# A hybrid attention encoder layer on eight cores: late weights cast into scratch memory, scratch laid out by token tile, and a few steps moved earlier

## The chip, the cores and the metric

The kernel runs on all 8 cores of one Trainium2 chip. Every core runs the same program on its own 4096 tokens and its own copy of the weights; nothing is exchanged between cores. The metric is the device time in microseconds (us) of the slowest core, lower is better. On each core five engines work at once, each through its own list of instructions in program order: TensorE (PE), VectorE (DVE), ScalarE (ACT), GpSimd (POOL) and SyncE (SP). Transfers are started from SP or from POOL and run on the core's 16 DMA engines; in this program all transfers that cast from f32 to bf16 are started from POOL (queue q0 in the profile), nearly all others from SP (queue q1).

## The reference

One encoder layer on `x` of shape (tokens, 1024):

```
h    = rms_norm(x) * g_mix
proj = h @ w_in                     # q_A k_A v_A | q_B k_B v_B | q_M | 3 x 1024 gate logits
o_A  = windowed attention, 8 heads of 64, +-128 keys, ALiBi, sink logit, QK-norm
o_B  = dilated attention, 3 groups of 4 heads of 128 with stride 1, 4, 16, combined by their denominators
o_M  = attention into 256 memory tokens (their k, v from rms_norm(mem) @ w_mem_kv)
z    = sum over the 3 branches of sigmoid(gate_b) * (o_b @ w_branch_b)
x    = x + z @ w_out
y    = x + relu(rms_norm(x) @ w_up)^2 @ w_down
```

`w_in` is 1024x8960, `w_branch` 3x512x1024, `w_out` 1024x1024, `w_up` 1024x4096, `w_down` 4096x1024, all f32 in memory; the matmuls take bf16.

## The kernel before

The 4096 tokens are 8 token tiles of 512 (`TT`, `NTT`). What one stage hands to a later one goes through scratch tensors in device memory: q and k of the branches, `VB` (v of branch B), `GT` (gates), `OT` (branch outputs), `H2T` (the normalised input of the MLP), each laid out as [channel block, 128, 4096 tokens], so that one token tile is rows of 512 tokens (1 KB). A helper adds the waits on semaphores; buffers are placed by hand (`place`), and a buffer that lies where an older one lay waits for the older one's last readers. An engine's order is the order in which the Python code emits.

The stages, with their times in the profile shown below:

1. **Projections** (to 667 us). 304 units, each 8 matmuls of 128x512 (L423), a mean of squares by a ones matmul (L466), Ln and Exp on ACT, one scaling on DVE (L486) and a store. The first 104 units go token tile by token tile, 13 each; between them the next tile of x is normalised: squares on ACT, `n_scale` on POOL, `n_trans` (8 transposes on PE into one bank, L353, evicted by DVE into `hT`, L361). The other 200 go through weight blocks with all 8 tiles each. w_in is loaded in blocks of 1 MB (as bf16) into three slots; `done_w` starts the next load of a slot after its last use. Outputs wait for their store in a ring of six 128 KB buffers (`sst`) or in two 1 MB buffers (`stg`), one for each row of 8 units.
2. **Branch A**, then **branch M** (667 to 1018 us). `run_attention` steps through items (scores, Exp, mask, two steps later the product with v). A `Pump` hands out fillers between the items by a fixed rate: here the 96 units of v of branch B.
3. **Branch B** (1018 to 1553 us). 176 items in two halves of the sequence; the fillers are the 192 gate units (`f_gate`: 8 matmuls L609, tanh on ACT L619, a scaling on DVE L622, a store into `GT`). The pump is set to finish 8 items before the end. Sums of numerators and denominators are kept in SBUF (`Nacc`, `Dacc`); per 512 tokens `b_final` takes Ln and Exp of the denominators, multiplies (L930) and stores to `OT`. In the late gates the branch weights and w_out are loaded (`p3_weights`).
4. **Merge** (1553 to 1894 us). For each tile, eight `merge_step`s (3x4 matmuls L1168, three products with the gates on DVE, two sums on POOL L1174, L1176, into `zT`) and four `wa_step`s (16 matmuls with w_out L1188, residual, norm) with `wb_step` (transposes, L1218) and `y_store`. The merge steps of tile t+1 lie between the `wa_step`s of tile t; those of tile 0 come ahead of everything. SP issues, in this order with the steps, the loads of x (five buffers, each reused after its `y_store` has landed), of the gates (six buffers) and of `OT`. POOL loads w_up in three pieces at tiles 1 to 3, the fourth and w_down at the end of the stage; each is a cast from f32.
5. **MLP** (1938 us to the end). For each tile 32x8 matmuls with w_up (L1334), square of relu, 64x4 with w_down (L1349), residual. `p4_hload` loads a tile of `H2T`.

Of the kernel before, what the change touches and what calls it, by code (L numbers as in the profile page):

```python
# [13 lines left out]
NT = 4096  # L14
D = 1024
# [164 lines left out]
def build_program():  # L180
# [26 lines left out]
    GT = dt_s("sGT", [24, 128, NT])  # L207
    VB = dt_s("sVB", [3, NT, 512])
    OT = dt_s("sOT", [12, 128, NT])
    H2T = dt_s("sH2T", [8, 128, NT])  # L210

    with ExitStack() as es:
# [387 lines left out]
        def f_gate(k, c, t):  # L600
# [12 lines left out]
            if k < 4 and c == 3 and t == NTT - 1:  # L613
# [30 lines left out]
        def p3_weights(i):  # L644
            lst, k, src, nm = (wbr, i, w_br_d, "wbr") if i < 3 else (wout, i - 3, w_out_d, "wout")
            lst[k] = place("%s%d" % (nm, k), [128, 4, D], BF16, 2 + 8 * i)
            cx.dma(pool, lst[k][1], lst[k][0][:], src[512 * k:512 * (k + 1), :].rearrange("(kc p) n -> p kc n", p=128),
                   writes=[lst[k][1]])
# [813 lines left out]
```

How the kernel before makes its waits and increments, by code:

```python
    def _wait(self, e, tok):  # L110
        sem, val, owner = tok
        if owner is e and e.name == "pe":
            return
        if e.waited.get(sem.key, 0) >= val:
            return
        e.h.wait_ge(sem.h, val)
        e.waited[sem.key] = val
# [28 lines left out]
    def op(self, e, fn, reads=(), writes=()):  # L146
        self._deps(e, reads, writes)
        inst = fn(e.h)
        e.count += 1
        inst.then_inc(e.sem.h, 1)
        tok = (e.sem, e.count, e)
        self._commit(tok, reads, writes)
        return tok
# [1 line left out]
    def dma(self, e, via, out, in_, reads=(), writes=(), part=False):  # L155
        slot = self._buf_slot(via)
        if part:
            assert via.w is not None and via.w[0] is slot.sem and not via.r and list(writes) == [via]
            self._deps(e, reads, ())
        else:
            self._deps(e, reads, writes)
        inst = e.h.dma_start(out=out, in_=in_)
        slot.count += 16
        inst.then_inc(slot.sem.h, 16)
        tok = (slot.sem, slot.count, None)
        self._commit(tok, reads, writes)
        return tok
```

## Time and profile before

| | |
|---|---|
| three runs | 2834.55, 2837.32, 3059.33 us (median 2837.32) |
| profiled execution, its own time | 2829.22 us |
| its span on the slowest core (core 5) | 2828.2 us; the eight cores 2812.4 to 2828.2 us |
| granted TensorE clock, mean of a core | 0.964 to 0.969 |
| PE, DVE, ACT, POOL busy (share of the span) | 2556.6 (90%), 1390.6 (49%), 1258.8 (45%), 379.4 us (13%) |
| DMA | 339 MB, mean 120 GB/s; q1 33.2% and q0 10.0% of 16 engines' span |

The profiled execution is one more run beside the three, 8.1 us under their median. "Busy" is time in which an engine had an instruction in work; a busy PE may still run at half its clock, which the granted clock tells (1.00 is full speed). A chain of waits is followed back from the last instruction: each piece is what the next one waited for.

### The profile page before, as it was taken

The numbers are of one execution on the slowest core, as the hardware profiler recorded it, in microseconds if no ns is written. First come the engines' busy times: TensorE is split into PE (matmuls) and PEld (weight loads), VectorE is DVE, ScalarE is ACT, GpSimd is POOL, SyncE is SP. The second block draws the span as 40 slices with busy tenths as digits, with TensorE's granted clock in tenths as the row PEclk, the third lists the DMA queues.
The fourth block names the chain that finished last, engine by engine and source line by source line (L and its number), as shares of the span: only waits on it lengthen the run. The fifth ranks groups of instructions, "written<-read, shape, count | busy, mean of one in ns | idle before, by whom it ended". The sixth has DMA issues, their size and how long they took to land.

```text
span 2828.2 us, 44304 instructions; the slowest of 8 cores (2812.4 to 2828.2 us)
## 1 busy us (share of the span) xinstructions
PE 2556.6 (90%) x13780; PEld 1238.6 (44%) x13780; DVE 1390.6 (49%) x2213; ACT 1258.8 (45%) x2190; POOL 379.4 (13%) x307
## 2 busy tenths in 40 slices
PE   5777999999999979988995897975999999999999
PEld 3333444444444335544553343432444444444444
DVE  4555568877777435655665564752132231231221
ACT  4555677777777756566566121331021121120220
POOL 2111000000000001332234554530000000000000
PEclk9999999999999989999998898997999999999999
DMA  6335333253223367646793899999012012012010
GB/s 146 96 110 131 83 85 91 75 149 86 75 72 98 116 192 201 169 145 186 192 220 104 235 244 248 281 224 197 23 53 75 23 52 75 16 60 75 8 53 30
DMA packets 285974, 339.04 MB, mean 120 GB/s; under 512 B 37040, under 2 KB 247216, under 8 KB 283184
## 3 DMA queue, kind: packets, MB, share of 16 engines
q1 hardware_dynamic: 253920, 293.73, 33.2%
q0 software_dynamic: 31824, 42.47, 10.0%
q8 instruction: 117, 1.92, 0.3%
q14 instruction: 113, 0.93, 0.1%
HBM read 251.72 MB, written 126.88 MB: 134 GB/s over the span
## 4 chain that ended last, share of the span: by engine, by line
PE 79%; DMA 6%; DVE 5%; ACT 4%; issue 4%; SPq 1%; POOL 1%; DVEq 0%; ACTq 0%; POOLq 0%
PE p_b L423 16%; PE p_b L1334 16%; PE p_b L1349 16%; PE p_b L609 10%; PE p_b L588 6%; PE p_b L736 4%; PE p_b L1168 4%; PE p_b L1188 3%; PE p_b L698 3%; DMA y<-t_xr 2%; PE p_b L466 2%; DMA t_h2Tt<-sH2T 2%; SPq L163 1%; ACT t_lnb L470 1%; DVE t_PT L726 1%
## 5 line engine op out<-in xcount | busy, mean ns | idle before, releaser
L423 PE MATMUL p_b<-t_hT,t_wt 128*128 128x512 bf16 x2112 | 511.5, 388 | 22.5 <-DVE t_hT L361 16.5
L1334 PE MATMUL p_b<-t_h2Tt,t_wup 128*128 128x512 bf16 x2048 | 445.2, 380 | 44.1 <-DMA t_h2Tt<-sH2T 44.1
L1338 ACT ACTIVATE t_rl<-p_b 128x512 f32<-128x512 f32 x256 | 152.9, 597 | 719.6 <-PE p_b L1334 717.3
L1349 PE MATMUL p_b<-t_wdn,t_upT 128*128 128x512 bf16 x2048 | 443.3, 379 | 0.0
L609 PE MATMUL p_b<-t_hT,t_wt 128*128 128x512 bf16 x1536 | 367.0, 385 | 13.0 <-ACT t_tgb L619 10.4
L1339 DVE TENSOR_TENSOR t_upT<-t_rl 128x512 bf16<-128x512 f32 x256 | 177.2, 692 | 315.2 <-ACT t_rl L1338 315.2
L423 PEld LDWEIGHTS p_b<-t_hT,t_wt 128*128 128x128 bf16 x2112 | 208.0, 99 | 274.8 <-issue 42.9
L1334 PEld LDWEIGHTS p_b<-t_h2Tt,t_wup 128*128 128x128 bf16 x2048 | 200.7, 98 | 286.6 <-issue 46.4
L1349 PEld LDWEIGHTS p_b<-t_wdn,t_upT 128*128 128x128 bf16 x2048 | 200.4, 98 | 241.6
L1354 DVE TENSOR_TENSOR t_x<-p_b,t_x 128x512 f32<-128x512 f32 x64 | 44.3, 692 | 391.9 <-PE p_b L1349 391.9
L609 PEld LDWEIGHTS p_b<-t_hT,t_wt 128*128 128x128 bf16 x1536 | 144.5, 99 | 161.6 <-issue 24.5
L619 ACT ACTIVATE t_tgb<-p_b,t_par 128x512 f32<-128x512 f32 x192 | 132.2, 689 | 171.1 <-PE p_b L609 93.2
L468 ACT ACTIVATE t_lnb<-p_b 128x512 f32<-128x512 f32 x268 | 159.3, 594 | 96.4 <-PE p_b L466 92.2
L588 PE MATMUL p_b<-t_wt,t_hT 128*128 128x512 bf16 x768 | 183.1, 382 | 0.0
L470 ACT ACTIVATE t_lnb<-t_lnb 128x512 f32<-128x512 f32 x268 | 169.0, 631 | 24.7
L622 DVE TENSOR_SCALAR t_gob<-t_tgb 128x512 bf16<-128x512 f32 x192 | 89.3, 467 | 179.9 <-ACT t_tgb L619 175.6
L1168 PE MATMUL p_b<-t_oT,t_wbr 128*128 128x512 bf16 x672 | 155.9, 390 | 21.1 <-DVE t_tb L1172 21.0
L486 DVE SCALAR_TENSOR_TENSOR t_stg<-p_b,t_par,t_lnb 128x512 bf16<-128x512 f32 x128 | 141.4, 1105 | 40.3 <-ACT t_lnb L470 40.2
L486 DVE SCALAR_TENSOR_TENSOR t_sst<-p_b,t_par,t_lnb 128x512 bf16<-128x512 f32 x136 | 101.7, 748 | 106.7 <-ACT t_lnb L470 106.1
L1195 ACT ACTIVATE t_sqj<-t_xr 128x1024 bf16<-128x1024 f32 x32 | 33.8, 1057 | 252.8 <-DVE t_xr L1192 252.8
L1172 DVE TENSOR_TENSOR t_tb<-p_b,t_gR 128x512 f32<-128x512 f32 x168 | 114.0, 690 | 61.6 <-DMA t_gR<-sGT 32.1
L443 ACT ACTIVATE t_sqb<-p_b 128x512 bf16<-128x512 f32 x134 | 80.0, 597 | 103.3 <-PE p_b L423 101.1
(111 smaller groups left out, 3105.5 us busy)
## 6 DMA issues: line engine op xcount, KB each, us to landing
sGT<-t_gob SPq DMA_DIRECT2D x192, 128.0 KB, 4.7
t_gR<-sGT SPq DMA_DIRECT2D x56, 384.0 KB, 11.7
t_wt<-w_in POOLq DMA_DIRECT2D x17, 1024.0 KB, 11.8
t_xt<-x SPq DMA_DIRECT2D x32, 512.0 KB, 6.7
t_xr<-x SPq DMA_DIRECT2D x32, 512.0 KB, 10.4
y<-t_xr SPq DMA_DIRECT2D x32, 512.0 KB, 13.1
t_x<-y SPq DMA_DIRECT2D x32, 512.0 KB, 5.9
y<-t_x SPq DMA_DIRECT2D x32, 512.0 KB, 2.6
```

The source lines that it names most:

```text
L423: i = h.matmul(a[:, :], lhsT=w[:, kc, u["wcol"]:u["wcol"] + 128], rhs=rhs[:, kc, :], start=(kc == 0), stop=(kc == 7))
L468: cx.op(act, lambda h: h.activation(out=l[:], in_=sp_[:, :], func=AF.Ln, scale=1.0 / u["hd"], bias=EPS), reads=[bsp], writes=[bl])
L470: cx.op(act, lambda h: h.activation(out=l[:], in_=l[:], func=AF.Exp, scale=-0.5), reads=[bl], writes=[bl])
L486: cx.op(dve, lambda h: h.scalar_tensor_tensor(out=o_ap, in0=a_ap, scalar=par[:, gcol:gcol + 1], in1=l_ap, op0=ALU.mult, op1=ALU.mult), rea ...
L588: ins = h.matmul(a[:, :], lhsT=hT[t][:, kc, s * 128:s * 128 + 128], rhs=w[:, kc, :], start=(kc == 0), stop=(kc == 7))
L609: ins = h.matmul(a[:, :], lhsT=w[:, kc, 128 * c:128 * c + 128], rhs=hT[t][:, kc, :], start=(kc == 0), stop=(kc == 7))
L619: cx.op(act, lambda h: h.activation(out=th[:], in_=a[:, :], func=AF.Tanh, scale=0.5, bias=par[:, P_HALFB + j:P_HALFB + j + 1]), reads=[ba, ...
L1168: ins = h.matmul(Y[:, :], lhsT=wbr[b][0][:, j, dc * 128:(dc + 1) * 128], rhs=o_[:, b * 4 + j, :], start=(j == 0), stop=(j == 3))
L1334: ins = h.matmul(U[:, :], lhsT=wu[:, kc, c % 8 * 128:c % 8 * 128 + 128], rhs=hT_[:, kc, :], start=(kc == 0), stop=(kc == 7))
L1338: cx.op(act, lambda h: h.activation(out=r_[:], in_=U[:, :], func=AF.Relu), reads=[bU], writes=[br])
L1339: cx.op(dve, lambda h: h.tensor_tensor(out=uo, in0=r_[:], in1=r_[:], op=ALU.mult), reads=[br], writes=[bu])
L1349: ins = h.matmul(A[:, :], lhsT=upT[q][0][:, c % 4, s * 128:(s + 1) * 128], rhs=wdn[q][0][:, c % 4, half * 512:(half + 1) * 512], start=(c ...
```

## The change

Six things change. (1) Fifteen transfers from POOL, spread over the projections, cast w_branch, w_out, w_up and w_down into four new bf16 scratch tensors, laid out as the later loads want them; these loads then read the scratch without a cast. (2) `GT`, `OT` and `H2T` are laid out by token tile, so that a load of a tile reads 3 KB, 12 KB and 8 KB in one piece for each partition. (3) The loads for branch B's first two tiles and its mask tables are issued 12 items before the end of branch M (`b_prologue`); v of branch B is projected in the order of groups 2, 1, 0. (4) The merge steps of tile 0, with their loads (`p3_first`), become the last fillers of branch B; the pump is set to end 2 items before the end. (5) A gate's scaling on DVE is emitted one gate or one step later than its tanh. (6) Smaller moves: the norm of the next x tile comes one or two units earlier; `b_final` has empty steps between its parts; `H2T` of tile 0 is loaded at the end of tile 6 of the merge; buffers are placed elsewhere.

```diff
-    GT = dt_s("sGT", [24, 128, NT])
+    GT = dt_s("sGT", [NTT, 8, 128, 3, TT])
     VB = dt_s("sVB", [3, NT, 512])
-    OT = dt_s("sOT", [12, 128, NT])
-    H2T = dt_s("sH2T", [8, 128, NT])
+    OT = dt_s("sOT", [NTT, 128, 12, TT])
+    WBRS = dt_s("sWBR", [3, 128, 4, D])
+    WOUTS = dt_s("sWOUT", [2, 128, 4, D])
+    WUPS = dt_s("sWUP", [4, 128, 8, 1024])
+    WDNS = dt_s("sWDN", [8, 128, 4, D])
+    H2T = dt_s("sH2T", [NTT, 128, 8, TT])
...
+        casts = []
+        for nm, n, scr, srcs, bs in (
+                ("br", 3, WBRS, [w_br_d[512 * i:512 * (i + 1), :] for i in range(3)], b_wbrs),
+                ("out", 2, WOUTS, [w_out_d[512 * i:512 * (i + 1), :] for i in range(2)], b_wouts),
+                ("up", 4, WUPS, [w_up_d[:, 1024 * i:1024 * (i + 1)] for i in range(4)], b_wups),
+                ("dn", 8, WDNS, [w_dn_d[512 * i:512 * (i + 1), :] for i in range(8)], b_wdns)):
+            for i in range(n):
+                casts.append(lambda i=i, scr=scr, src=srcs[i], b=bs: cx.dma(
+                    pool, b, scr[i], src.rearrange("(kc p) n -> p kc n", p=128), writes=[b], part=i > 0))
...
-                us[5 + i]["after"].append(lambda j=j: n_scale(j))
-                us[7 + i]["after"].append(lambda j=j: n_trans(j))
-            us[4]["after"].append(lambda js=js: n_rstd(js[0], js[-1] + 1))
+                us[4 + i]["after"].append(lambda j=j: n_scale(j))
+                us[5 + i]["after"].append(lambda j=j: n_trans(j))
+            us[3]["after"].append(lambda js=js: n_rstd(js[0], js[-1] + 1))
...
+            if ui >= 132 and ui % 8 == 4 and casts:
+                casts.pop(0)()
...
-            cx.op(dve, lambda h: h.tensor_scalar(out=go[:], in0=th[:], scalar1=0.5, scalar2=0.5,
-                                                 op0=ALU.mult, op1=ALU.add), reads=[bth], writes=[bgo])
-            g_late.append(lambda: cx.dma(sp, bgo, GT[j][:, t * TT:(t + 1) * TT], go[:], reads=[bgo],
+            g_mid.append(lambda: cx.op(dve, lambda h: h.tensor_scalar(out=go[:], in0=th[:], scalar1=0.5, scalar2=0.5,
+                                                                      op0=ALU.mult, op1=ALU.add),
+                                       reads=[bth], writes=[bgo]))
+            g_late.append(lambda: cx.dma(sp, bgo, GT[t, j % 8, :, j // 8, :], go[:], reads=[bgo],
                                          writes=[b_GT[j][t]]))
-            while len(g_late) > 2:
+            while len(g_mid) > 1:
+                g_mid.pop(0)()
...
-        v_units = [(lambda g=g, t=t, s=s: f_v(g, t, s)) for g in range(3) for t in range(NTT) for s in range(4)]
+        g_mid, g_late = [], []
+
+        v_units = [(lambda g=g, t=t, s=s: f_v(g, t, s)) for g in (2, 1, 0) for t in range(NTT) for s in range(4)]
...
+            lst, k, scr, b = (wbr, i, WBRS, b_wbrs) if i < 3 else (wout, i - 3, WOUTS, b_wouts)
+            lst[k] = place("w3_%d" % i, [128, 4, D], BF16, 2 + 8 * i)
+            cx.dma(pool, lst[k][1], lst[k][0][:], scr[k], reads=[b], writes=[lst[k][1]])
...
+                while g_mid:
+                    g_mid.pop(0)()
...
+        def b_prologue():
+            nonlocal WBt, b_wbt, WOt, b_wot, WSt, b_wst
+            WBt, b_wbt = place("WBt", [128, 8, 512], BF16, 146)
+            WOt, b_wot = place("WOt", [128, 4, 128], BF16, 154)
+            WSt, b_wst = place("WSt", [128, 2, 4, 64], BF16, 155)
+            for i in range(2):
+                ring_slot(i)
+                load_pair(i, 2 * i, 0)
+            cx.dma(sp, b_wot, WOt[:], wo_d[:, :, :], writes=[b_wot])
+            cx.dma(sp, b_wst, WSt[:], ws_d[:, :, :, :], writes=[b_wst])
+            cx.dma(sp, b_wbt, WBt[:], wb_d[:, :, :], writes=[b_wbt])
...
-            return f1, f2, f3, lambda: None, f4
+            return f1, none, f2, none, f3, none, f4
...
+        hook.setdefault(len(items) - 12, []).append(b_prologue)
...
-        gpump = Pump(g_units, len(halves[0][0]) + len(halves[1][0]) - 8)
...
+        def p3_first():
+
+            gring[:] = [place("gF%d" % i, [128, 3, TT], BF16, 42 + 3 * i) for i in range(4)]
+            tb[:], b_tb[:] = zip(*[place("tbF%d" % i, [128, TT], F32, 54 + 2 * i) for i in range(3)])
+            zT[0] = place("zF", [128, 8, TT], BF16, 60)
+            oTt[0] = place("oF", [128, 12, TT], BF16, 68)
+            p3_o_load(0, 0)
+            for dc in range(4):
+                p3_g_load(0, dc)
...
-            cx.dma(sp, bg, g_[:], GT[dc:24:8, :, t * TT:(t + 1) * TT].rearrange("c p t -> p c t"),
+            cx.dma(sp, bg, g_[:], GT[t, dc],
...
-            cx.dma(pool, wup[q][1], wup[q][0][:], w_up_d[:, 1024 * q:1024 * (q + 1)].rearrange("(kc p) n -> p kc n", p=128),
-                   writes=[wup[q][1]])
+            cx.dma(pool, wup[q][1], wup[q][0][:], WUPS[q], reads=[b_wups], writes=[wup[q][1]])
...
+        n_b = len(halves[0][0]) + len(halves[1][0])
+        g_units += [p3_first, none, none]
         for dc in range(8):
-            p3_g_load(0, dc)
+            g_units.append(lambda dc=dc: (merge_step(0, dc), p3_g_load(0, dc + 4) if dc < 4 else None))
+        gpump = Pump(g_units, n_b - 2)
...
+        xr[:], b_xr[:] = zip(*[place("xr%d" % i, [128, D], F32, 156 + 4 * i) for i in range(NXR)])
         for j in range(3):
             p3_x_load(j)
-        for dc in range(2):
-            merge_step(0, dc)
-        NG3 = 6
+        oTt[2] = place("oT1", [128, 12, TT], BF16, 120)
+        p3_o_load(1, 2)
         gring[:] = [place("gR%d" % i, [128, 3, TT], BF16, 90 + 3 * i) for i in range(NG3)]
         gn[0] = 0
+        for dc in range(NG3):
+            p3_g_load(1, dc)
...
+                h2Tt.append(place("h2Tt0", [128, 8, TT], BF16, 146))
+                p4_hload(0)
```

POOL's list in the projections, from the load of w_in's block for kb1 on; `t_wt_55` to `57` are the three slots of w_in. Before:

```order
L163 DMA t_wt_56<-w_in 128x8x512
L163 DMA t_wt_57<-w_in 128x8x512
L163 DMA t_wt_55<-w_in 128x8x512
L163 DMA t_wt_56<-w_in 128x8x512
L163 DMA t_wt_57<-w_in 128x8x512
```

Now (`sWBR`, `sWOUT`, `sWUP`, `sWDN` are the new scratch tensors):

```order
L163 DMA t_wt_56<-w_in 128x8x512
L163 DMA sWBR<-w_branch 512x1x1024 x2
L163 DMA t_wt_57<-w_in 128x8x512
L163 DMA sWBR<-w_branch 512x1x1024
L163 DMA sWOUT<-w_out 512x1x1024 x2
L163 DMA sWUP<-w_up 1024x1x1024
L163 DMA t_wt_55<-w_in 128x8x512
L163 DMA sWUP<-w_up 1024x1x1024 x3
L163 DMA sWDN<-w_down 512x1x1024
L163 DMA t_wt_56<-w_in 128x8x512
L163 DMA sWDN<-w_down 512x1x1024 x4
L163 DMA t_wt_57<-w_in 128x8x512
```

The casts wait for nothing of their own, so each group starts as soon as the load ahead of it has been issued, and the next load of w_in is queued behind it.

PE's list at the end of the second token tile of the projections (`t_hT_48`), where the next tile (`t_hT_49`) is transposed; `t_xn` are the two buffers that POOL's scaling writes. Before:

```order
L466 MATMUL p_b<-t_sqb_60,t_onesblk 128x512
L353 MATMUL p_b<-t_ident,t_xn_82 128x128 x8
L423 MATMUL p_b<-t_hT_48,t_wt_57 128x512 x8
L466 MATMUL p_b<-t_sqb_58,t_onesblk 128x512
L353 MATMUL p_b<-t_ident,t_xn_83 128x128 x8
L423 MATMUL p_b<-t_hT_48,t_wt_57 128x512 x8
L466 MATMUL p_b<-t_sqb_59,t_ones_45 128x512
L353 MATMUL p_b<-t_ident,t_xn_82 128x128 x8
L423 MATMUL p_b<-t_hT_48,t_wt_57 128x512 x8
L466 MATMUL p_b<-t_sqb_60,t_ones_45 128x512
L353 MATMUL p_b<-t_ident,t_xn_83 128x128 x8
L423 MATMUL p_b<-t_hT_49,t_wt_55 128x512 x8
```

Now (line numbers are those of the changed file, 16 higher here):

```order
L369 MATMUL p_b<-t_ident,t_xn_83 128x128 x8
L439 MATMUL p_b<-t_hT_48,t_wt_57 128x512 x8
L482 MATMUL p_b<-t_sqb_60,t_onesblk 128x512
L369 MATMUL p_b<-t_ident,t_xn_82 128x128 x8
L439 MATMUL p_b<-t_hT_48,t_wt_57 128x512 x8
L482 MATMUL p_b<-t_sqb_58,t_onesblk 128x512
L369 MATMUL p_b<-t_ident,t_xn_83 128x128 x8
L439 MATMUL p_b<-t_hT_48,t_wt_57 128x512 x8
L482 MATMUL p_b<-t_sqb_59,t_ones_45 128x512
L439 MATMUL p_b<-t_hT_48,t_wt_57 128x512 x8
L482 MATMUL p_b<-t_sqb_60,t_ones_45 128x512
L439 MATMUL p_b<-t_hT_49,t_wt_55 128x512 x8
```

The last transposes lie two units of 8 matmuls ahead of the first matmul that reads the new tile, where they lay directly ahead of it.

PE's list at the end of branch B; `t_vsl` and `t_ones` mark an item's products, `t_qtb` its scores, `t_oF` is the tile of `OT` that the merge steps of tile 0 read. Before, from the last item on:

```order
L736 MATMUL p_b<-t_PB_12433,t_vsl_12428 128x128
L736 MATMUL p_b<-t_PB_12433,t_ones_45 128x128
L736 MATMUL p_b<-t_PB_12433,t_vsl_12428 128x128
L736 MATMUL p_b<-t_PB_12433,t_ones_45 128x128
L1168 MATMUL p_b<-t_oF,t_wbr_18074 128x512 x4
L1168 MATMUL p_b<-t_oF,t_wbr_18394 128x512 x4
L1168 MATMUL p_b<-t_oF,t_wbr_18705 128x512 x4
```

Now, three items behind the last gate unit (the first of the eight merge steps):

```order
L762 MATMUL p_b<-t_PB_12480,t_ones_45 128x128
L724 MATMUL p_b<-t_qtb_12260,t_ksl_12258 128x256
L724 MATMUL p_b<-t_qtb_12260,t_ksl_12258 128x128 x2
L1197 MATMUL p_b<-t_oF,t_w_0_17942 128x512 x4
L1197 MATMUL p_b<-t_oF,t_w_1_18247 128x512 x4
L1197 MATMUL p_b<-t_oF,t_w_2_18561 128x512 x4
L762 MATMUL p_b<-t_PB_12481,t_vsl_12259 128x256
L762 MATMUL p_b<-t_PB_12481,t_ones_45 128x256
L762 MATMUL p_b<-t_PB_12481,t_vsl_12259 128x128
```

The eight merge steps of tile 0 lie between the last items; behind the last item comes the first `wa_step` of tile 0. On SP the loads of `t_oF` and of four gate buffers are issued behind the last gate unit, ahead of the loads for the last tile of branch B.

## Rows read from the trace of the kernel before

**Rows 1.** Page, first line: the slowest core's span.

```profile
span 2828.2 us, 44304 instructions; the slowest of 8 cores (2812.4 to 2828.2 us)
```

**Rows 2.** Busy time by stretch: us, engines' busy us, granted clock, DMA share, GB/s.

```profile
24.00:295.00 271.00, 213.32 (x1231) 104.98 (x1232) 147.49 (x221) 149.65 (x270) 39.95 (x36) 0.92 0.43 112
295.00:667.00 372.00, 369.21 (x1705) 166.91 (x1704) 275.90 (x379) 275.95 (x469) 5.24 (x6) 1.00 0.34 94
...
1654.00:1760.00 106.00, 84.78 (x412) 38.52 (x409) 53.62 (x76) 24.36 (x45) 43.44 (x36) 0.90 0.95 245
1760.00:1894.00 134.00, 132.68 (x712) 63.72 (x712) 95.93 (x129) 43.30 (x80) 68.41 (x56) 0.99 0.91 263
1894.00:1945.00 51.00, 7.22 (x31) 3.17 (x32) 2.65 (x4) 3.90 (x7) 3.71 (x5) 0.56 1.06 220
```

**Rows 3.** Chain of waits, whole span: start us, us, what.

```profile
1018.45 8.99 DMA t_ksl<-sKB
...
1547.41 3.44 POOL t_Nacc L930 x2
1553.22 9.82 DMA t_oF<-sOT
...
1590.81 6.41 PE p_b L1188 x16
1597.21 7.77 PE p_b L1168 x36
...
1674.32 22.53 DMA y<-t_xr
...
1804.66 3.45 PE p_b L1188 x16
...
1840.98 3.45 PE p_b L1188 x16
...
1889.80 3.47 PE p_b L1188 x16
1894.79 42.86 DMA t_h2Tt<-sH2T
1937.78 7.03 PE p_b L1334 x24
```

**Rows 4.** DMA queues (packets, MB, share of 16 engines) and issues, 1894 to 1945 us.

```profile
q0 software_dynamic: 2813, 5.57, 71.0%
q1 hardware_dynamic: 2820, 5.64, 35.3%
...
t_h2Tt<-sH2T SPq DMA_DIRECT2D x1, 1024.0 KB, 42.9
```

**Rows 5.** The same, 1760 to 1894 us (merge, up to its last tile).

```profile
q1 hardware_dynamic: 21168, 33.22, 81.1%
```

**Rows 6.** The same, 1945 to 2828 us (MLP).

```profile
q1 hardware_dynamic: 17062, 40.19, 12.4%
```

**Rows 7.** The same, 295 to 667 us (projections).

```profile
q1 hardware_dynamic: 12528, 28.32, 21.2%
q0 software_dynamic: 6275, 6.32, 12.0%
...
sKB<-t_stg SPq DMA_DIRECT2D x8, 1024.0 KB, 3.9
```

**Rows 8.** PE's waits, 24 to 295 us: line, releaser: us, times, longest.

```profile
PE p_b L353 <- DVE t_hT L361: 20.6, 17, 1.9
PE p_b L423 <- DVE t_hT L361: 16.5, 8, 2.3
```

**Rows 9.** PE's waits, 1018 to 1553 us (branch B).

```profile
PE p_b L698 <- DMA t_ksl<-sKB: 19.1, 3, 15.0
```

**Rows 10.** Timeline of PE near the end of branch B: its last gate unit.

```profile
1517.80 1.89 PE L609 MATMUL p_b<-t_hT,t_wt 128*128 128x512 bf16 x8
```

**Rows 11.** Groups by line, shapes apart: busy us, mean ns, idle before.

```profile
L1174 POOL TENSOR_TENSOR t_tb<-t_tb,t_tb 128x512 f32<-128x512 f32 x64 | 81.2, 1269 | 147.6 <-DVE t_tb L1172 147.6
```

More of the change, by code:

```diff
@@ new lines, in build_program @@
+        items = []
+        hook = {}
+        for qt in range(NTT):
+            st_ = qt // 4
+            if qt + 1 < NTT:
+                hook.setdefault(len(items), []).append(lambda q=qt + 1: load_q(q))
+            for hh in range(4):
+                gi = grp[0]
+                grp[0] += 1
+                for j in range(2):
+                    items.append(dict(
+                        nq=TT, s_list=[(MKT[:, hh, 256 * st_ + 128 * j:256 * st_ + 128 * j + 128], qtm[qt % 2][:, hh, :], 0, 1)],
+                        kq_bufs=[b_mkt, b_qtm[qt % 2]], scale=sc_m, shift=-SHIFT_B, mask=None, mask_bufs=[],
+                        pv=[(bank[NB[gi % 2]][:, :], MV[:, 2 * st_ + j, hh * 128:hh * 128 + 128], 0, TT),
+                            (bank[DB_[gi % 2]][:, :], ones128[:], 0, TT)],
+                        starts=[j == 0, j == 0], stop=(j == 1), v_bufs=[b_mv, b_ones],
+                        out_bufs=[b_bank[NB[gi % 2]], b_bank[DB_[gi % 2]]], grp_id=gi, bank=gi % 2))
+                items[-1]["post"] = m_post(qt, hh, gi)
@@ new lines, in build_program @@
+        hook.setdefault(len(items) - 12, []).append(b_prologue)
+        run_attention(items, hook, vpump, [2, 3])
+        assert vpump.i == len(v_units)
+        run_later(True)
+        Nacc, b_nacc = place("Nacc", [128, 4, 2048], F32, 82, 16)
+        Dacc, b_dacc = place("Dacc", [128, 4, 2048], F32, 114, 16)
+        ring_slot(2)
+        set_pt("PB", 186)
+        rD, b_rD = zip(*[place("rD%d" % i, [128, 512], F32, 190 + 2 * i) for i in range(2)])
+        tgb, b_tgb = zip(*[place("tgb%d" % i, [128, TT], F32, 194 + 2 * i) for i in range(2)])
@@ L1092, in build_program @@
+        gob, b_gob = zip(*[place("gob%d" % i, [128, TT], BF16, 198 + i) for i in range(6)])
         for S2 in range(2):
@@ L1181, in wa_step @@
             x_, bx = xr[j % NXR], b_xr[j % NXR]
-            z_, bz = zT[t % 2]
+            z_, bz = zT[0 if t == 0 else 1 + t % 2]
             for half in range(2):
@@ new lines, in build_program @@
+        n0 = len(halves[0][0])
+        for k_, v_ in halves[1][1].items():
+            hook_all[n0 + k_] = v_
+        starts = sorted(hook_all)
+        hook2 = {}
+        for si, st in enumerate(starts):
+            if si < 2:
+                continue
+            at = (starts[si - RB + 1] + 3) if si >= RB else 0
+            assert at <= st
+            hook2.setdefault(at, []).extend(hook_all[st])
+        run_attention(allitems, hook2, gpump, [2, 3])
+        gpump.drain()
+        g_flush()
```

171 lines of the change are left out of this document (59 added, 112 removed).

## The prediction

> **What bounds the kernel now.** I read the page first: 2828.2 us of span [rows 1], PE busy 90% of it. So a gain can come only from stretches where PE waits or runs at half clock. Next, busy time by stretch [rows 2]. The reader is to see that the projections after 295 us leave PE 3 us of 372 idle, with the DMA engines a third busy, while in the merge the DMA share is 0.91 to 0.95, PE has 21 us of 106 idle at 1654 us, and 44 of 51 at 1894 us. Then the chain of waits [rows 3], to see what ended those waits: DMA pieces, at 1018 (first keys of branch B), at 1553 (`OT` for the first merge steps), at 1674 (one of two stretches in which SP waited for a store of y, with the gate loads queued behind it), and at 1894 (the MLP's first input, 42.86 us). The MLP from 1937.78 us to the end is PE at full clock; nothing in the change touches its steady part. Last, the DMA queues by stretch [rows 4 to 7], which price a megabyte.
>
> **What a megabyte costs.** Share times stretch over MB gives us of all 16 engines. SP's queue: 0.811 x 134 / 33.22 = 3.27 in the merge [rows 2, 5] and 0.124 x 883 / 40.19 = 2.72 in the MLP, where rows of 4 KB prevail [rows 6]. POOL's casts: 0.710 x 51 / 5.57 = 6.5 [rows 2, 4], and 0.120 x 372 / 6.32 = 7.06 in the projections [rows 2, 7].
>
> A token tile of the merge moves 3.15 MB of gates, 1.57 of `OT`, 2.10 of x, 2.10 of y and 1.05 of `H2T`: 9.97 MB, 32.6 us at 3.27. A piece of w_up (2.10 MB) adds 13.7 us at 6.5. Together 46.3, against a PE period of 36.3 us (1804.66 to 1840.98 [rows 3]). Ten us too many for each of the three tiles with w_up: 30 us. From the first merge step of tile 1 (1597.21) to the end of the last `wa_step` (1889.80 + 3.47) the trace has 296 us; seven periods less the first 3.45 us, plus the last tile's four steps at about 4.1, would be 267. The 29 us missing are those 30. So the weight casts stall the merge, and that is what the change takes away.
>
> **The change part by part**, against the profiled execution (2829.2 us, 8.1 under the median of the runs).
>
> Merge, steady part. Weights read as bf16 cost between 2.72 and 6.5 us for a MB; the new layouts put the tile between 2.72 and 3.27. Sum 27.1 + 5.7 = 32.8 at best, 32.6 + 5.7 = 38.3 if only the cast's cost goes. Against 36.3 the stall is 0 to 6 us over three tiles. I take 6, since x and y keep their old form: **-23**, bounds -29 and 0 (0 if the weights keep their price).
>
> Entry of the MLP. From 1893.3 to 1937.78 are 44.5 us. `H2T` tile 0 is now asked for a tile earlier, and the five w_down loads that filled q0 (71% [rows 4]) have no cast. What is late next would be w_up's fourth piece, needed 24/32 of a 55 us pass later, 2.10 MB. **-43**, bounds -44 and -35.
>
> Entry of the merge. From the end of branch B's last product (1547.41 + 3.44) to 1597.21 are 46.4 us: `OT`, then eight merge steps, then the first `wa_step` [rows 3]. Now the first `wa_step` has its input, and the first merge step of tile 1 waits for three tiles of x, its `OT` and one gate block, issued in this order: 3.5 MB, 9.6 us at 2.72, 11.6 at 3.27. I take 11.4: **-35**, bounds -38 and -24 (x and `OT` at twice the time).
>
> End of branch B. The eight merge steps took 27.8 us at the start of the merge (1563.04 to 1590.81), set by POOL: two sums of 1.27 us each [rows 11] and what lies between them, 3.5 us a step against 2.6 of PE. All of that moves with them: 96 matmuls, 24 products on DVE, 16 sums on POOL, and thirteen loads on SP, ahead of which SP waits for the last gate matmul (their buffers lie on its weights), with the last tile of branch B queued behind. From the last gate unit's end (1519.5 [rows 10]) to the last product (1550.85) there were 31.3 us, most of them idle on PE. Now: 9.8 for `OT` to land (as at 1553), 27.8 for the steps, some 5 for POOL's own sums of branch B between them, about 10 for the last block's Ln, Exp and product: 52.6, less 2 because gates now come a little denser. **+19**, bounds 0 (all in the idle time) and +35.
>
> Start of branch B. PE waited 15.0 us once for keys [rows 9]. The loads are now issued 12 items earlier; the 8.99 us of the transfer [rows 3] fit in. The masks come last on SP and may still be awaited: **-12**, bounds -15 and -4.
>
> Projections, first 104 units. PE waited 8 times, 16.5 us, for the next tile's last eviction [rows 8]; two units of PE work now lie in between. The 20.6 us on the single transpose bank stay. The granted clock was 0.92 over 271 us [rows 2], that is 22 us; I credit 5, as one kind of idle before the slow stretches goes. POOL's scaling has one unit less of lead; I charge 1.5. **-20**, bounds -38 (all of wait and clock) and +19 (each of 32 transposes late by the 1.1 us of a scaling, the old wait gone).
>
> The casts: 22.0 MB at 7.06 make 155 us of the DMA engines, in 372 us of which 0.34 is taken [rows 2, 7]; 245 are free. They are hidden by the PE-bound projections: **0**, bounds 0 and +30. On POOL nothing else waits there but w_in's loads; at most 7.3 MB (52 us) lie ahead of one, which is needed 62 us or more after its issue. That cover is gone if a cast in device memory costs over some 15 us for a MB; no transfer from memory to memory is in this trace.
>
> Gates in two halves, b_final's empty steps, order of v: 0, bounds -14 and +14, 2 us for each of seven blocks. In the full stretches of branch B PE has no gap for DVE to close, and a block's Exp comes later, directly ahead of the product that waits for it.
>
> Sum: -23 - 43 - 35 + 19 - 12 - 20 = **-114**, so 2715 for an execution like the profiled one; 8 more for the median: **2723 us**.
>
> **Rivals.** (a) The DMA engines still bound the merge: the bytes are the same but for the casts. For it: 0.91 even in the good stretch. Then the 23 stay and the first loads take 10 more: 2756. Against it: the price of the casts alone accounts for the stall. Chance 0.12. (b) The end of branch B becomes POOL's: sums, `Dacc`, the last products and masks in one line, and DVE's masks behind them, +25 over my term: 2748. Chance 0.08. (c) The casts slow the projections moderately, by 30: 2753. Chance 0.04.
>
> (d) Slower than before: the casts starve SP's stores. Each row of eight units ends in a 1 MB store from one of two buffers, which must land within the next row, 372/24 = 15.5 us; it took 3.9 [rows 7]. Beside casts at 71% of the engines a 1 MB load took 42.9 us [rows 4]. If stores took that, each row during the 155 us of casts, ten of them, would stall 27.4 us: +274, 2997. It cancels the gain from 27 us a store, and is 2% slower from 33. Against it: in that stretch q1 still moved 5.64 MB in 51 us, 110 GB/s, with other transfers ahead of the load; the projections need 28.32 MB in 372 us, 76 GB/s, and 1 MB at 110 GB/s is 9.5 us. Chance 0.04.
>
> The Trainium skill, "DMA: Bandwidth & Descriptors", section "Queues, rings and completion order", says that each DMA engine takes turns between the queues that have work, a packet at a time. By that rule a store of 3.9 us alone would take about 8 (an estimate from the rule and that row), and (d) would cost nothing; by the 42.9 us it would cost 274. No run here shows a store beside memory-to-memory casts.
>
> **Chances and range.** My forecast keeps 0.72, with its own range 2690 to 2755. (a), (b), (c) end at 2748 to 2756. All terms at their good ends together are unlikely; projections and clock at theirs give 2705, with branch B's end hidden 2686. At the bad side, (a) with half of (b) is 2768. Range **2685 to 2768**. About 2%, 57 us, is what I count as told from no change; the line is 2781. Above it lie (d), and combinations of the bad bounds (0.06). Faster 0.90, same 0.06, slower 0.04.
>
> **What would show it.** Right: no DMA piece over 12 us in the chain between the end of branch B and the MLP; a merge period of 36 to 38 us in tiles 1 to 3; the MLP starting near 1823 us; PE idle under 10 us in the 200 later units of the projections; the last gate unit some 50 us ahead of branch B's last product. Wrong: stores of `stg` landing after 15 us, waits of PE on w_in's blocks, a DMA share near 1 in the merge with SP waiting for y, or PE waiting for `t_xn` in the first units.

## The result, and the profile after

Four executions of the changed kernel took 2748.84, 2751.27, 3009.49 and 3062.79 us; in the last two cores 4 to 7 ran at a granted clock of 0.85 to 0.89, against 0.98 in the first two, and here and below kernels are compared without such executions. The ratio to the kernel before is 0.970, 95% interval [0.966, 0.974], **faster**. The profiled execution took 2751.27 us, 78 less than the 2829.2 of the one before. The forecast was 2723 with a range of 2685 to 2768: the two lower times lie in it, 26 and 28 us above the forecast; the median of all four, 2880, does not.

The page of the changed kernel, its span and the row of engines:

```profile
span 2750.2 us, 44208 instructions; the slowest of 8 cores (2722.0 to 2750.2 us)
PE 2539.0 (92%) x13780; PEld 1231.8 (45%) x13780; DVE 1407.3 (51%) x2213; ACT 1258.4 (46%) x2190; POOL 390.3 (14%) x324
```

Busy time by stage on its slowest core (1): the stretch, its length, busy us (and instructions) of PE, PEld, DVE, ACT, POOL, then granted clock, DMA share, GB/s. The stages are: first 104 projection units with the memory units; later 192 units; branch A, the memory branch and the way to branch B's first scores; branch B to its last gate product; its tail to the last product of `b_final`; the entry of the merge, up to the first merge step of tile 1; the merge; the entry of the MLP, up to its first down product; the rest.

```profile
0.00:262.00 262.00, 201.92 (x1259) 101.40 (x1260) 156.14 (x232) 156.55 (x288) 49.87 (x45) 0.99 0.55 132
262.00:667.00 405.00, 381.54 (x1732) 169.24 (x1729) 284.21 (x390) 282.80 (x480) 19.34 (x24) 0.99 0.90 144
667.00:1010.00 343.00, 307.25 (x1706) 152.00 (x1706) 209.43 (x448) 252.91 (x510) 1.75 (x2) 0.98 0.40 106
1010.00:1490.00 480.00, 451.75 (x3342) 258.46 (x3340) 298.51 (x509) 303.30 (x468) 127.69 (x97) 0.98 0.69 186
1490.00:1565.00 75.00, 39.80 (x229) 20.16 (x227) 41.26 (x53) 23.70 (x29) 44.34 (x33) 0.84 0.30 91
1565.00:1582.00 17.00, 0.00 (x0) 0.00 (x0) 1.38 (x2) 2.70 (x5) 0.28 (x1) 0.50 0.84 259
1582.00:1852.00 270.00, 269.08 (x1416) 128.49 (x1416) 191.50 (x258) 81.14 (x150) 144.37 (x119) 0.99 0.88 288
1852.00:1917.00 65.00, 58.53 (x268) 26.33 (x266) 24.77 (x35) 20.99 (x36) 2.64 (x5) 0.95 0.67 232
1917.00:2750.00 833.00, 829.16 (x3842) 375.72 (x3840) 200.13 (x290) 134.32 (x225) 0.00 (x0) 1.00 0.12 46
```

The second row and the fifth of the kernel before, between the same points of the program (core 5):

```profile
295.00:676.00 381.00, 374.42 (x1727) 168.98 (x1725) 283.15 (x388) 282.80 (x480) 6.11 (x7) 0.99 0.34 93
...
1520.00:1551.00 31.00, 10.41 (x87) 7.38 (x84) 17.07 (x24) 16.74 (x20) 15.48 (x12) 0.63 0.25 77
```

The reader is to see where PE still idles: 23 us in the later units, where it idled 7 before, at a DMA share that went from 0.34 to 0.90 (its work there also takes 7 us longer, 381.5 for 374.4); and 35 of 75 in the tail of branch B, where it idled 21 of 31. The table sets the stages (us, median of the eight cores' traces) beside the forecast's terms, which came from the slowest core.

| stage | before | after | difference | forecast |
|---|---|---|---|---|
| first 104 units, memory units | 289.4 | 262.1 | -27 | -20 |
| later units | 379.9 | 402.6 | **+23** | 0 |
| branch A, memory branch, start of B | 352.6 | 342.0 | -11 | -12 |
| branch B to the last gate | 490.2 | 476.4 | -14 | in the next |
| tail of branch B | 30.9 | 74.7 | **+44** | +19 |
| entry of the merge | 42.7 | 15.6 | -27 | -35 |
| merge | 296.5 | 268.8 | -28 | -23 |
| entry of the MLP to its first down product | 102.6 | 64.4 | -38 | -43 |
| rest of the MLP | 833.0 | 833.0 | 0 | 0 |

The chain of waits of the changed kernel (core 1: start us, us, what), its long DMA pieces and some pieces of the merge:

```profile
340.07 16.61 DMA sQM<-t_sst
357.60 20.45 DMA sQM<-t_sst
...
477.47 17.91 DMA sKB<-t_stg
995.03 10.07 DMA sOT<-t_oM
...
1499.59 9.38 DMA t_oF<-sOT
...
1569.56 12.74 DMA t_oT<-sOT
1582.44 10.80 PE p_b L1197 x36
...
1617.88 3.45 PE p_b L1217 x16
...
1654.20 3.45 PE p_b L1217 x16
...
1838.48 21.86 DMA t_xr<-x
1866.31 51.05 PE p_b L1384 x232
```

Stores of 128 KB stand in the chain of the projections with 17 and 20 us, where the chain of before had none [rows 3]. The merge runs at PE's period, 1654.20 - 1617.88 = 36.3 us, in the tiles that load w_up: the stall with the y stores [rows 3] is gone. At the end of the merge the chain goes through a load of x.

DMA of core 1, 262 to 667 us: two queues (packets, MB, share of 16 engines) and two stores (KB, median us to landing):

```profile
q0 software_dynamic: 18385, 29.44, 60.9%
q1 hardware_dynamic: 12528, 28.32, 28.7%
...
sKB<-t_stg SPq DMA_DIRECT2D x8, 1024.0 KB, 15.1
...
sQM<-t_sst SPq DMA_DIRECT2D x32, 128.0 KB, 12.6
```

Against [rows 7] POOL's queue has 23.1 MB more and 0.609 x 405 - 0.120 x 372 = 202 us more of the engines, 8.7 us a MB; SP's has the same bytes and 0.287 x 405 - 0.212 x 372 = 37 us more. The 1 MB store went from 3.9 to 15.1 us.

The stall is not where the engines are fullest. Two stretches of core 1: in the first the units store from the six 128 KB buffers, in the second mostly from the two of 1 MB.

```profile
268.00:400.00 132.00, 115.89 (x513) 49.76 (x512) 69.06 (x112) 83.82 (x143) 3.98 (x5) 0.97 0.88 126
400.00:520.00 120.00, 119.27 (x553) 53.88 (x552) 95.51 (x124) 90.12 (x154) 8.09 (x10) 1.00 0.99 151
```

DVE's waits for a small and a large store, 262 to 667 us (us in total, times, longest):

```profile
DVE t_sst L502 <- DMA sQM<-t_sst: 28.4, 14, 3.7
...
DVE t_stg L502 <- DMA sKB<-t_stg: 3.3, 2, 2.5
```

PE idles 16 of 132 us at a share of 0.88, and 0.7 of 120 at 0.99. A 128 KB store that lands after 12 to 20 us comes late for six buffers, which last six units, about 12 us; a 1 MB store that lands after 15 is just in time for the buffer of the row after next.

### The profile page after: what moved, and what is told of

Read it like the earlier page. It is cut to its first block, busy times and chain, and to the rows that moved or that the text cites. A ratio compares the mean times of both kernels' runs of the same rounds, so it can differ in the third digit from the quotient of the medians.

```text
span 2750.2 us, 44208 instructions; the slowest of 8 cores (2722.0 to 2750.2 us)
## 1 busy us (share of the span) xinstructions
PE 2539.0 (92%) x13780; PEld 1231.8 (45%) x13780; DVE 1407.3 (51%) x2213; ACT 1258.4 (46%) x2190; POOL 390.3 (14%) x324
## 4 chain that ended last, share of the span: by engine, by line
PE 80%; DMA 6%; issue 4%; DVE 4%; ACT 4%; POOL 1%; SPq 1%; DVEq 0%; ACTq 0%; POOLq 0%
PE p_b L1399 16%; PE p_b L1384 16%; PE p_b L439 12%; PE p_b L627 11%; PE p_b L1197 6%; PE p_b L606 6%; PE p_b L762 5%; PE p_b L1217 3%; PE p_b L724 3%; DMA sQM<-t_sst 2%; PE p_b L482 1%; ACT t_lnb L484 1%; DMA t_xr<-x 1%; DVE t_PT L752 1%; ACT t_lnb L486 1%
## 5 line engine op out<-in xcount | busy, mean ns | idle before, releaser
L1197 PE MATMUL p_b<-t_oT,t_w 128*128 128x512 bf16 x672 | 151.3, 384 | 23.4 <-DMA t_oT<-sOT 23.4
L1201 DVE TENSOR_TENSOR t_tb<-p_b,t_gR 128x512 f32<-128x512 f32 x168 | 115.8, 691 | 39.9 <-PE p_b L1197 33.5
L752 DVE TENSOR_TENSOR t_PB<-t_PB,t_WBt 128x384 bf16<-128x384 bf16 (+1 forms) x116 | 97.9, 844 | 59.9 <-ACT t_PB L742 59.8
L163 POOL DMA_DIRECT2D t_wt<-w_in x18 | 16.4, 911 | 753.6 <-PE p_b L482 399.3
```

Source lines behind the costliest of these rows:

```text
L1197: ins = h.matmul(Y[:, :], lhsT=wbr[b][0][:, j, dc * 128:(dc + 1) * 128], rhs=o_[:, b * 4 + j, :], start=(j == 0), stop=(j == 3))
```

## Experiments

All edits are made to the changed kernel unless said otherwise; stage times are medians over the eight cores of the profiled execution. The casts are 17 transfers (3 of w_branch, 2 of w_out, 4 of w_up, 8 of w_down), not the fifteen of the description above. Where the text counts experiments it goes by the order in which they were planned: first the casts released one at a time, second all in branch A, third the merge steps back, fourth the down weights later, fifth the norms alone, sixth the casts thin, seventh the six sum tiles, eighth three edits together, ninth the first loads in the tail.

### The casts: released one at a time

```
-            if ui >= 132 and ui % 8 == 4 and casts:
-                casts.pop(0)()
+                casts.pop(0)(b_bank[acc_of(ui - 1)].w)
```

(the argument is the matmul that the transfer now waits for; the lines that pass it on are left out)

> All of the change, but each of the 17 casts also waits until the projection product two units back is done, so that one is released every 8 units (about 15 us) instead of 2 to 4 at once behind each weight load. Theory 1 (the casts come in bursts, in which SP's stores of projection rows land 15 to 20 us after their issue in place of 3.9, the six store buffers run out, and VectorE and then TensorE wait): the later 200 projection units shrink from 401 us to about 388, the whole to about 2739. Rival (the total of 64 MB that the casts move is what costs, however it is spread over these units): 401 stays within 4 us, the whole stays at 2751.

Later units 397.7 (402.6 with the change as it is), five executions of 2738.62 to 2767.79 us, median 2743.28. The bursts are 5 of the 23 us; the rest stayed. POOL's queue on its core 0, 261 to 663 us:

```profile
q0 software_dynamic: 18194, 29.25, 62.2%
```

Two of DVE's waits there (releaser: us in total, times, longest):

```profile
DVE t_stg L508 <- DMA sQB<-t_stg: 16.0, 2, 14.0
DVE t_sst L508 <- DMA sQM<-t_sst: 11.6, 6, 4.4
```

The engines are as full as before. DVE waits less for the small stores (28.4 us on core 1 of the change), but now 14 us at once for a 1 MB store: the casts, at one per 15 us, make a queue that only ends after the last one. Neither number came out, and the rival's, at most 4 us, was the nearer.

### The casts: all in branch A

The pop in the projections is taken out; branch A gets a hook every 11 items:

```
+        for k in range(17):
+            hook.setdefault(4 + 11 * k, []).append(lambda: casts.pop(0)(b_bank[2].w))
```

> All of the change, but the 17 casts are released one by one, every 11 items of branch A, where the DMA engines are 30 to 40% busy in the profile, none in the projections. Theory 1 (casts delay the stores of the projections): the later 200 units go back to 378 us (-23), branch A with the memory branch lengthens by 0 to 6, the whole is 2728 to 2734. Rival (the 23 us of the later units have another cause than the casts): no change in the later units, whole 2751. Second rival (the casts cost the same wherever they run): the later units -23, branch A +20, whole about 2748.

The later units are back at 379.9: the casts, and they alone, cost the 23 us there. But branch A to the start of B went from 342.0 to 386.0, and the kernel is slower than the change, 2769 to 2773 us: both theory 1's figure and the second rival's were too low. One stretch by busy time (core 0, columns as above):

```profile
644.00:800.00 156.00, 123.55 (x664) 61.77 (x665) 85.62 (x193) 91.89 (x190) 6.89 (x9) 0.88 0.97 144
```

Three pieces of its chain of waits:

```profile
720.52 20.45 DMA t_qtz<-sQA
...
746.09 40.29 DMA sVB<-t_vst
...
800.65 24.81 DMA t_qtz<-sQA
```

A DMA share of 0.97, and a store of 0.5 MB that takes 40 us. Branch A looked empty at a mean share of 0.3 to 0.4, but pieces of 1 and 2 MB, one in 17 us on average, filled it locally.

### The casts: thin

21 pieces of 1 MB, 12 in the later units, 9 in branch A (the lines that cut w_up's pieces in two are left out):

```
+            if ui >= 120 and ui % 16 == 8 and len(casts) > 9:
+                casts.pop(0)(b_bank[acc_of(ui - 1)].w)
...
+        for k in range(len(casts)):
+            hook.setdefault(4 + 21 * k, []).append(lambda: casts.pop(0)(b_bank[2].w))
```

> All of the change, with the casts cut into 21 pieces of 1 MB of result, each released by TensorE's progress: 12 in the later 200 projection units, one every 16 units (30 us), 9 in branch A, one every 21 items (27 us). Theory 5 (the DMA engines are full: the casts of 21 MB at about 9 us for a MB, beside 28 MB of stores and loads, fill 0.93 of the later 402 us, and stores wait in line wherever that is so): with the share at about 0.7 in both stretches the later units take 384 us or less (404 with the change as it is), branch A and the memory branch up to the first scores of branch B 343 to 350 (343), the whole 2730 to 2738. Rival (each cast costs a fixed delay of TensorE, 1 us or more, wherever it runs): the later units 392, branch A +10 to +20, whole 2745 to 2755.

Later units 379.9, branch A to B 343.1 (342.0), 2726.1 to 2728.4 us: the whole 23 us came back, and next to nothing was paid elsewhere. Theory 5 held. The size of the pieces, their spacing and the number in each stage changed together; which of them does it was not tried apart. The two stretches by busy time (core 0):

```profile
263.00:644.00 381.00, 374.78 (x1728) 169.18 (x1726) 283.18 (x388) 282.14 (x480) 15.08 (x19) 0.99 0.62 127
644.00:892.00 248.00, 222.72 (x1336) 116.37 (x1336) 172.77 (x392) 183.52 (x382) 7.30 (x10) 0.99 0.60 124
```

Its DMA, a store of 263 to 644 us, then POOL's queue and a store of 644 to 892 us:

```profile
sQM<-t_sst SPq DMA_DIRECT2D x32, 128.0 KB, 4.5
...
q0 software_dynamic: 6768, 11.47, 34.2%
...
sVB<-t_vst SPq DMA_DIRECT2D x18, 512.0 KB, 3.2
```

At a share of 0.6 these stores land in 3 to 5 us, the 1 MB ones in 7. With the 1.78 MB and 6.0% that q0 has in branch A without casts, a cast costs (0.342 x 248 - 0.060 x 245) / (11.47 - 1.78) = 7.2 us a MB there, near the forecast's 7.06, against 8.7 where they crowd. In the later units, with 19.63 MB and 39.4% on that queue, it is (0.394 x 381 - 0.120 x 372) / (19.63 - 6.32) = 7.9.

### The norms alone, on the kernel before

```
-                us[5 + i]["after"].append(lambda j=j: n_scale(j))
-                us[7 + i]["after"].append(lambda j=j: n_trans(j))
-            us[4]["after"].append(lambda js=js: n_rstd(js[0], js[-1] + 1))
+                us[4 + i]["after"].append(lambda j=j: n_scale(j))
+                us[5 + i]["after"].append(lambda j=j: n_trans(j))
+            us[3]["after"].append(lambda js=js: n_rstd(js[0], js[-1] + 1))
```

> The kernel before, with one part of the change alone: the next tile's normalization and transposes one to two units earlier in the first 104 units. Theory 4 (TensorE's waits for the next tile's transposes, 17 us, were also what kept the granted clock at 0.89 to 0.94 there, so that the earlier order gives back waits and clock): the first 104 units with the memory units end at 262 us in place of 288 to 296 on the eight cores, granted clock 0.97 or more in 40 to 220 us, the whole about 2808. Rival (the forecast's sum: only 20 us, 5 of them clock): end at 269 to 275, clock 0.93 to 0.95, whole 2815 to 2818. Rival (the gain came with other parts of the change): no difference.

First units 261.7 (289.4 before), 2806 to 2816 us, ratio 0.988 [0.981, 0.995]. Core 0, two stretches:

```profile
40.00:100.00 60.00, 48.91 (x309) 24.20 (x308) 36.98 (x56) 37.65 (x68) 10.37 (x10) 0.97 0.39 113
100.00:160.00 60.00, 49.18 (x323) 24.79 (x322) 37.51 (x57) 38.27 (x70) 9.63 (x9) 1.00 0.37 115
```

The end is theory 4's, and the clock is 0.97 to 1.00 where it was 0.92 [rows 2], a mean of stretches at 2.4 and at 1.2 GHz. The wait on the next tile's evictions, 16.5 us [rows 8], is 1.5 in the changed kernel. Waits and clock came back together; that the waits held the clock down is not shown, for the clock does not follow from the order for certain: in the next experiment core 0 had 0.79 to 0.81 from 40 to 288 us with the same order, and it and core 1 ended these units at 287 to 288 us.

### The merge steps back at the start of the merge

```
-        g_units += [p3_first, none, none]
-        for dc in range(8):
-            g_units.append(lambda dc=dc: (merge_step(0, dc), ...
-        gpump = Pump(g_units, n_b - 2)
+        gpump = Pump(g_units, n_b - 8)
```

and behind branch B the loads and steps in the order of before, in the new layouts.

> All of the change, but the eight merge steps of tile 0 stand at the start of the merge again, with the eight gate buffers, six tb tiles and four product banks of before, and the gates are spread up to eight items before the end of branch B. Theory 2 (the steps as filler ran as a chain of 5 us each through three tb tiles, and earned nothing): last gate to last product of branch B back from 67 us to about 31, the stretch from there to the first merge step of tile 1 from 17 to about 42 (21 us of products and the wait for the first loads), together 73 against 84: whole about 2740. Rival (the filler covers the landing of the loads, as forecast, only dearer): the stretch to tile 1 goes to 52 or more, together 84 to 90, whole 2751 to 2760.

Branch B to the last gate 481.5, tail 31.2, entry 43.0, together 555.7 against 476.4 + 74.7 + 15.6 = 566.7 with the fillers and 563.8 before; the merge is another 2 us shorter. The times are 2735.61 us, 13 under the change's best, and 2761.07, whose trace has the 287 to 288 us of cores 0 and 1 named above. As filler the steps cost 11 us more than at the start of the merge: theory 2.

### Six sum tiles in the tail

```
-            tb[:], b_tb[:] = zip(*[place("tbF%d" % i, [128, TT], F32, 54 + 2 * i) for i in range(3)])
+            ... for i, kb in enumerate((54, 56, 58, 80, 194, 196))])
```

(the scalings of gates that are still pending are also emitted ahead of these buffers)

> All of the change, but the eight merge steps in the tail of branch B get two sets of three tb tiles in place of one. Theory 6 (a step takes 5 us since its first product waits until GpSimd's second sum of the step before has read the tb tile: 0.7 + 0.7 + 1.3 + 1.3 us and the handing over): steps of about 4 us, last gate to last product of branch B 75 to 66 us, whole 2741. Rival (GpSimd's own work there, 41 us of sums, branch B's sums and masks, is the bound): within 3 us of 75, whole 2750.

Tail 71.6 us, so -3, and 2746.93 to 2751.11 us: the rival's figure, and theory 6 falls; that GpSimd is the bound, the rival's reason, is not shown by it. PE still waited for DVE's products (core 0, 1486 to 1580 us):

```profile
PE p_b L1200 <- DVE t_tbF L1204: 8.7, 7, 4.0
```

These are waits for one of two product banks, behind DVE's masks for branch B. Whether banks or DVE's order sets the step was not tried.

### The down weights later

`dn_load(0)`, `(3)` and `(4)` move from the end of merge tile 6 behind `dn_load(1)`, which waits for the merge's last output product.

> All of the change, but three of the w_down loads (0, 3, 4: 3 MB) are issued behind w_down 1, after the last output product of the merge, instead of 20 us earlier beside w_up 3. Theory 3 (these loads share the DMA engines with the last x row tile, which lands 22 us after its issue, so that the last row's sum, its h2 and the MLP's second block wait): the x load lands in about 10 us, TensorE's waits around the start of the MLP fall by 6 to 8 us, whole about 2744. Rival (the same bytes only delay the next thing, h2's own round trip or the first down products, which need all eight weight tiles 28 us later): no change, 2751, or up to 5 us longer if the down products wait.

Entry of the MLP 56.0 us on every core (64.4), which is 0.7 above one 55.25 us pass: theory 3, a little better than expected. The times are 2738.61, 2742.79, 2764.80 and 2768.62 us; in the last, whose trace this is, cores 4 and 5 took 499 and 506 us from branch B's first scores to its last gate, where the median took 476, so the stage is the better measure.

### Three edits together, and the worth of the scratch weights

Merge steps back, down weights later, thin casts:

> The change with three edits at once: merge steps of tile 0 back at the start of the merge (as in the third experiment, -12 to -15 there), three w_down loads later (as in the fourth, -5 to -9), thin casts (as in the sixth, -14 to -20 by theory 5). If they add up: 2708 to 2716. By the rival on the casts: 2725 to 2732.

2702.72 to 2706.01 us: they add up, and a little better than forecast. From here the casts alone were taken out:

```
-            cx.dma(pool, wup[q][1], wup[q][0][:], WUPS[q], reads=[b_wups], writes=[wup[q][1]])
+            cx.dma(pool, wup[q][1], wup[q][0][:], w_up_d[:, 1024 * q:1024 * (q + 1)].rearrange(...), ...
```

(the same for the other three matrices)

> The combined kernel of the eighth experiment without the casts into scratch: the weights of merge and MLP are loaded late from the f32 inputs with a cast, as before the change; the new layouts stay. Theory 8 (the forecast's: a cast on the way costs 6.5 us for a MB against 3, and the merge and the MLP's entry are where that is paid): the merge from its first step of tile 1 to its end 275 to 290 us (266.5 with scratch weights), the MLP's entry to the first down product 75 to 90 (56), the later projection units 380 either way, whole 2732 to 2760. Rival (the layouts alone take the stall away): merge within 3 us of 266.5, entry within 5 of 56, whole about 2706.

Merge 284.2 (266.5 with casts), entry 61.4 (56.0), rest of the MLP 848.6 (833.2): 39 us in all, so theory 8, except that the MLP's share fell mostly behind the first down product. The times, 2764.41 and 2767.01 us, lie above the range expected, since cores 2 and 3 took 511 and 512 us to the last gate, where the median took 482; the span of the median core is 2738.2 (2701.5). A w_up piece of 2 MB takes 32.7 us to land, 14.2 with casts. Its DMA issues, core 0, 1540 to 1824 us:

```profile
t_wup<-w_up POOLq DMA_DIRECT2D x4, 2048.0 KB, 32.7
```

PE's longest wait there for weights, 1540 to 1990 us:

```profile
PE p_b L1396 <- DMA t_wdn<-w_down: 11.8, 3, 5.2
```

So of the 30 us between the merge before (296.5) and with the three edits (266.5), 12 come without the scratch weights, the layouts first among what is left, and 18 with them.

### The first loads in the tail

To the three edits, `p3_first` comes back as the last unit of the gates' list, with the loads of OT and eight gate blocks, but without the steps:

```
+        g_units += [none] * 2 + [p3_first]
+        gpump = Pump(g_units, n_b - 5)
```

> The combined kernel of the eighth experiment, with one edit: the nine loads for tile 0 of the merge (its OT and eight gate blocks) are issued behind the last gate product, in the tail of branch B, while the merge steps themselves stay at the start of the merge. Theory 7 (what can be hidden in the tail is the landing of the loads, not the work of the steps): TensorE's wait of 22 us for OT after its last product of branch B falls by the 9 us of the transfer and the 2 of its issue, the stretch from the last product of branch B on VectorE or GpSimd to the first merge step of tile 1 from 43 to 31, whole 2692 to 2696. Rival (SP, which waits for the last gate product and then issues nine loads, delays branch B's last keys or stores by as much): whole 2702 to 2708.

One execution, 2687.23 us, tail 29.5, entry 29.2 (43.3): theory 7. PE's wait for OT in the kernel with three edits (core 0, 1471 to 1560 us), and its longest wait in this one (core 6 of its second run, 1460 to 1560 us):

```profile
PE p_b L1207 <- DMA t_oF<-sOT: 21.9, 1, 21.9
```

```profile
PE p_b L1207 <- DVE t_tb L1211: 5.3, 1, 5.3
```

> The kernel of the ninth experiment again, since three of its four executions had a die at a lower clock: 2684 to 2690, a ratio to the kernel before of 0.948 to 0.951. By the rival (the one good execution was lucky): 2700 or more.

Five executions of 2687.28 to 2690.32 us, ratio to the kernel before **0.947 [0.946, 0.949]**: the version that beats both, 2.2% under the change.

### The change again

> The change as it is, again, on the same chip as the two kernels above, for more runs: 2745 to 2753, later projection units 398 to 405, tail of branch B 75 us on every core.

2744.13, 2748.79 and 2777.78 us, later units 404.0, tail 74.9: as before. The ratio, 0.974 [0.967, 0.981], is wide because of the third; in it cores 2 and 3 took 503 us to the last gate, the median 475.

## Why the prediction was right and wrong

The direction and the bottlenecks were right; the sum of the terms was -114, the profiled executions give -78. Two steps lost most: the casts 23 us and the end of branch B 25; smaller misses on the bad side are 14, and 26 on the good side, which leaves 36. That 2749 and 2751 us lie in the range is partly luck: 14 of those 26 were gained ahead of the last gate, where no gain was forecast.

**Casts: failed.** "245 are free. They are hidden by the PE-bound projections: 0" compared engine time with engine time. The casts and the slower stores took 202 + 37 us in place of 155, so the free time was all but used up, and small stores stood in line: the 128 KB ones took 12.6 us (17 and 20 in the chain), which six buffers do not cover. The price, +23, is near rival (c)'s. Rival (d) named starved stores, but those of `stg`; its test, stores of `stg` after 15 us, came true with 15.1, within the 15.5 a row allows, and these stores cost DVE little (3.3 us for those of k_B). By the Trainium skill, "DMA: Bandwidth & Descriptors", section "Queues, rings and completion order", the prediction had estimated about 8 us for a 1 MB store beside casts and no loss; the changed kernel does not agree, 15.1, and the thin casts come near it, 7. By the load in [rows 4] it was 42.9 us and 274 us lost: the 15.1 lies below, and the 40.29 us of the second experiment, for half the bytes, show that the long landing occurs too. The cover of w_in's loads was mis-stated as well: 62 us over 7.3 MB is 8.5 us a MB, not 15; the casts took 8.7, and PE waited for no block of w_in there.

**End of branch B: mis-sized.** The term added 9.8 for OT, 32.8 for the steps and 10 for the last block, less 2. By the changed kernel's timeline: 19.1 from the last gate to the first step (1490.0 to 1509.1), 41 for the steps (to 1550.2), 15 for what follows (to 1565.3), so 75 in place of 50.6. Two of PE's waits in it:

```profile
PE p_b L1197 <- DMA t_oF<-sOT: 12.9, 1, 12.9
PE p_b L1197 <- DVE t_tbF L1201: 12.1, 8, 4.0
```

The idle 20 us of PE there were a chain of branch B's last items, and the filler steps run through the same engines. Pieces of the chain of waits before (core 5), then now (core 1), where a mask of branch B on DVE (L752) stands ahead of a step's product with a gate (L1201), and that ahead of the next step's matmuls:

```profile
1523.28 1.27 POOL t_Dacc L960
...
1525.91 1.91 ACT t_Dacc L918
...
1533.41 3.42 DVE t_Nacc L930 x2
```

```profile
1538.10 0.77 DVE t_PB L752
...
1540.06 0.69 DVE t_tbF L1201
...
1540.88 1.04 PE p_b L1197 x4
```

So a step lengthens the chain; which engine sets its length is open after the seventh experiment. 14 us come back because the gates end earlier. Rival (b), 25 over the term, named this size, and that it is POOL's line is not shown (POOL busy 44 of 75 us); the third experiment shows that the move lost 11 us, and the ninth that its loads alone earn 14.

**First units: undersized,** -27 for -20, and -32 between the slowest cores of the two traces (294.7 to 262.5). That the wait on evictions would go was right; of the 22 us of clock 5 were credited, and nearly all of it came. The norms alone give the same end.

**Start of branch B:** -12 forecast, -11 found, on the path through oM's store (995.03), not the masks. **Gates in halves, layout of the stores:** 0 within 14; with the steps moved back 9 us are still gained before the last gate. Which of these edits earns them was not tried apart.

**Merge:** -28 for -23, the period 36.3 us as forecast. **Entry of the merge:** -27 for -35: SP came to the load of OT 4.3 us after branch B's end, behind stores and x's loads, and OT took 12.74 us, 17 in all for the 11.4 taken. **Entry of the MLP:** -38 for -43. "What is late next would be w_up's fourth piece" was wrong: late next was the last x row tile, 21.86 us beside four weight loads, and moving three of them gave 8. The MLP's first product came at 1855 and not at 1823, 30 of these 32 us because the merge ended that much later than forecast; its products ran through from 1866.31 only, and the chain had two DMA pieces over 12 us where none was expected.

## What to carry to other kernels

Work moved under a stage by its mean DMA share is hidden only as long as the small transfers with few buffers still land in time: cut it in pieces and tie each to the progress of the bounding engine. A share near 0.6 cost nothing in either stage here. A share alone does not tell: at 0.88 PE idled 16 of 132 us in the projections and 1 of 270 in the merge, and at 0.99 it idled 0.7 of 120 where the stores had large buffers. Casts only beside the rows with large buffers were not tried. A pause at the end of a stage is often a chain of latencies: put loads in it, whose landing is all that has to be hidden, not work for the engines that the chain runs through. And when a term has waits and a low clock in the same stretch, ask what the stretch is worth if both go.

## What the runs showed of the hardware

- A transfer from memory to memory with a cast cost 7.2 us of 16 engines a MB counted on its queue at a share of 0.60, 7.9 at 0.62 in another stage, 8.7 at 0.90; the other queue's price rose with it, from 0.212 x 372 / 28.32 = 2.8 to 0.287 x 405 / 28.32 = 4.1 us a MB.
- The same 0.5 MB store took 3.2 us (median) at a share of 0.60 and 40.29 in one place at 0.97 (median 10.6 over that stage).
- In several traces two neighbouring cores alone lost some 25 us in one stage at a lower clock: in the first experiment, from 1300 to 1400 us, core 7 was granted 0.79 and core 5 1.00, at 96.65 and 98.75 us of PE busy, and cores 6 and 7 took 497 and 503 us for branch B up to the last gate, where the median took 476. A median over the cores of a trace shows a stage better than its slowest core.
